# Head 0 of a retention block on x without modulation: scale in the weights, shift as a bias, loads and PSUM banks reordered

### What does this kernel compute?

```python
def rms_norm(x, g):
    return x * lax.rsqrt(jnp.mean(x * x, axis=-1, keepdims=True) + EPS) * g
...
sh_x, sc_x, gt_x = jnp.split(silu(c) @ w_mod + b_mod, 3, axis=-1)
hx = rms_norm(x, norm_g) * (1.0 + sc_x) + sh_x           # per core (2048, 1024)
hc = rms_norm(ctx, norm_g) * (1.0 + sc_c) + sh_c         # (256, 1024), needs k and v alone
q, k, v, z_a, u, v_g, z_b, g_a, g_b = split_columns(hx @ w_in)
qh, kh = axial_rope(q * 256 ** -0.5), axial_rope(k)      # 4 heads of 256
ret = retention_forward(qh, kh, v) + retention_backward(qh, kh, v)   # chunks of 128 tokens
y_a = head_group_norm(ret) * silu(z_a)
y_b = chunk_spatial_gating(u, v_g) * silu(z_b)
merged = sigmoid(g_a) * (y_a @ w_proj_a) + sigmoid(g_b) * (y_b @ w_proj_b)
out = rms_norm(x + gt_x * (merged @ w_out), final_norm_g)
```

### What does the change do?

For the first two blocks of head 0, x is transposed tile by tile and copied, without scale and shift, to `xnT`. Scale is multiplied into copies of head 0's weights (`wkq`, `wz`), and what the shift adds is computed once for each output column (`pe_bias`, 6 groups of 8 matmuls with one column) and added when k and q go through the rotation (rope) and when z goes through its Silu. The modulation's pieces are cut anew: four with all of scale, then four with all of shift; the shift pieces are asked for once x tile 8 has landed, x tiles 8 to 11 once `wm3` has landed, tiles 12 to 17 once `wm7` has. The modulated rows are still made, in SBUF, for v, for k of block 3 and for the later stages. q of blocks 0 and 1 and z of the same tokens wait unshifted in SBUF, brought out of PSUM by ACT. q of blocks 2 and 3 moves into the backward sweep of head 0, in the place of four z products that now run in the lead-in; the rotation of q of blocks 1 to 3 moves there too. The four gate products (`wm8` to `wm11`) move from the backward to the forward sweep of head 0. PSUM banks are assigned anew.

```diff
+    m = Cursor(nc, rtmp_at)
+    wm = [m.take(f"wm{i}", [128, 2, 8, 128], BF16) for i in range(4)] * 2
+    raw = [Cursor(nc, ring_at + 2 * 8192 + 4096 * (1 - i)).take(f"raw{i}", [128, 2, 512], F32) for i in range(2)]
+    m = Cursor(nc, ring_at + 3 * 8192)
+    wkq = m.take("wkq", [128, 2, 8, 256], BF16)
+    wz = m.take("wz", [128, 8, 256], BF16)
+    xnT = Cursor(nc, tb_at).take("xnT", [128, 8, 1024], BF16)
+    wm += [Cursor(nc, ya_at + 8192 + 4096 * (i - 8)).take(f"wm{i}", [128, 2, 8, 128], BF16) for i in range(8, 12)]
 
...
-    rope_units = [(0, 0, "k"), (0, 1, "k"), (0, 0, "q"), (0, 1, "q")] + qk_units[4:]
+    raw_units = [(0, 0, "k"), (0, 0, "q"), (0, 1, "k"), (0, 1, "q")]
+    qk_order = raw_units + [(0, 2, "k"), (0, 3, "k"), (0, 2, "q"), (0, 3, "q")] + qk_units[8:]
+    rope_units = [(0, b, "k") for b in blocks] + [(0, b, "q") for b in (0, 2, 3, 1)] + qk_units[8:]
+    unshifted = raw_units + [(0, 2, "k")]
...
     def v_bank(h, b):
-        return 2 if h == 0 and b == 2 else 0
+        return (6, 0, 6, 0)[b] if h == 0 else 0
...
     def pe_first(pe, kt):
 
-        src = hxd_done if kt in hx_dve[0] else hxa_done
-        pe.wait_ge(src.sem, src[0, kt])
-        if kt < 7:
-            pe_xtk(pe, kt + 1)
+        pe.wait_ge(ab_done.sem, ab_done["weights", kt // 2])
         for b, s in ((0, "k"), (0, "q"), (1, "k")):
             w = 1 if s == "k" else 0
-            if kt == 0 and b == 0:
-                pe.wait_ge(d_wh[w].sem, d_wh[w][0])
             for half in range(2):
-                last = pe.matmul(ps[pair_bank(0, b, s) + half][:], wh[:, w, kt, half * 128:(half + 1) * 128],
-                                 hxT[:, kt, b * 512:(b + 1) * 512], start=(kt == 0), stop=(kt == 7))
+                last = pe.matmul(ps[pair_bank(0, b, s) + half][:], wkq[:, w, kt, half * 128:(half + 1) * 128],
+                                 xnT[:, kt, b * 512:(b + 1) * 512], start=(kt == 0), stop=(kt == 7))
             if kt == 7:
                 last.then_inc(qk_mm.sem, 1)
-
-    def pe_pair0(pe, b, s):
-
-        bank = pair_bank(0, b, s)
-        w = 0 if s == "q" else 1
-        for i in range(2):
-            if s == "k":
-                pe_hx(pe, b, i)
+        pe.matmul(ps[6][:], wkq[:, 0, kt, 0:128], xnT[:, kt, 512:1024], start=(kt == 0), stop=(kt == 7))
+
+    def pe_q1(pe):
+
+        pe.wait_ge(raw_out.sem, raw_out["q0lo"])
+        group(pe, ps[2][:], [(wkq[:, 0, kt, 128:256], xnT[:, kt, 512:1024]) for kt in range(8)]).then_inc(qk_mm.sem, 1)
+
+    def pe_zraw(pe, t):
+
+        dt, tb = divmod(t, 2)
+        if t == 0:
+            pe.wait_ge(ab_done.sem, ab_done["wz"])
+        if t < 3:
+            pe.wait_ge(raw_out.sem, raw_out[("q0hi", "q1lo", "q1hi")[t]])
+        else:
+            pe.wait_ge(xn_done.sem, xn_done[9])
+        group(pe, ps[zraw_bank(t)][:], [(wz[:, kt, dt * 128:(dt + 1) * 128], xnT[:, kt, tb * 512:(tb + 1) * 512])
+                                        for kt in range(8)]).then_inc(z_mm.sem, 1)
+
+    def pe_k2(pe, half):
+
+        if half == 0:
+            pe.wait_ge(xn_done.sem, xn_done[11])
+        last = group(pe, ps[2 + half][:], [(wkq[:, 1, kt, half * 128:(half + 1) * 128], hxT[:, kt, 1024:1536])
+                                           for kt in range(8)])
+        if half == 1:
+            last.then_inc(qk_mm.sem, 1)
+
+    def pe_bias(pe):
+
+        pe.wait_ge(ab_done.sem, ab_done["shift", 7])
+        for i in range(6):
+            w, half = (1, 0, 3)[i // 2], i % 2
+            last = group(pe, ps[7][:, 32 + i:33 + i],
+                         [(wh[:, w, kt, half * 128:(half + 1) * 128], bcb[:, kt:kt + 1]) for kt in range(8)])
+        last.then_inc(mod_mm.sem, 1)
+
...
     def pe_start(pe):
+        for t in range(8):
+            pe_xtk(pe, t)
         pe_mod(pe, 0)
-        pe_xtk(pe, 0)
-        for kt in range(8):
-            if kt < 7:
-                pe_mod(pe, kt + 1)
-            pe_first(pe, kt)
-        pe_pair0(pe, 1, "q")
-        pe_v0(pe, 0)
-        pe_xtr(pe, 2, 0)
-        pe_v0(pe, 1)
-        pe_xtr(pe, 2, 1)
-        pe_pair0(pe, 2, "k")
-        pe_pair0(pe, 2, "q")
-        pe_v0(pe, 2, [0])
-        pe_xtr(pe, 3, 0)
-        pe_xtr(pe, 3, 1)
-        pe_v0(pe, 2, [1])
-        pe_pair0(pe, 3, "k")
-        pe_pair0(pe, 3, "q")
+        pe_first(pe, 0)
+        for j in range(1, 4):
+            pe_mod(pe, j)
+            pe_first(pe, 2 * j - 1)
+            pe_first(pe, 2 * j)
+        pe_first(pe, 7)
+        pe_q1(pe)
+        for t in range(3):
+            pe_zraw(pe, t)
+        pe_mod(pe, 4)
+        pe_xtk(pe, 8)
+        pe_xtk(pe, 9)
+        pe_mod(pe, 5)
+        pe_xtk(pe, 10)
+        pe_xtk(pe, 11)
+        pe_zraw(pe, 3)
+        pe_mod(pe, 6)
+        pe_k2(pe, 0)
+        pe_mod(pe, 7)
+        pe_k2(pe, 1)
+        pe_bias(pe)
+        for b in range(3):
+            pe_v0(pe, b)
+        for t in range(12, 16):
+            pe_xtr(pe, t)
+        pe_k3(pe)
         pe_v0(pe, 3, [0])
-        pe_xtr(pe, 4, 0)
-        pe_xtr(pe, 4, 1)
+        for t in range(16, 18):
+            pe_xtr(pe, t)
         pe_v0(pe, 3, [1])
         pe_ctx0(pe, 0)
         pe_ctx0(pe, 1)
...
                 pe_part(pe, h + 1, 3 + 3 * c + p)
             if c == NT - 1:
                 pe_part(pe, h + 1, 51)
+            if h == 0 and b == 2:
+                pe_mod(pe, c)
...
+    def dve_xn(dve, t):
+
+        dve.wait_ge(xtk_done.sem, xtk_done[t])
+        dst = xnT if t < 8 else hxT
+        dve.tensor_copy(out=dst[:, :, t * 128:(t + 1) * 128],
+                        in_=psb(xtk_bank(t))[:].rearrange("p (a b) -> p a b", a=8)).then_inc(xn_done.sem, 1)
+
+    def dve_scale(dve, j):
 
         dve.wait_ge(mod_mm.sem, mod_mm[j])
-        if j < 8:
-            if j == 0:
-                dve.wait_ge(b1_done.sem, b1_done[0])
-            dve.scalar_tensor_tensor(out=acol[:, :, j], in0=ps[7][:, 4 * j:4 * j + 2], scalar=b1col[:, j:j + 1],
-                                     in1=colv[:, 24 + j:25 + j].broadcast_to([128, 2]), op0=ALU.add, op1=ALU.mult)
-            dve.tensor_scalar(out=bcol[:, :, j], in0=ps[7][:, 4 * j + 2:4 * j + 4], scalar1=colv[:, j:j + 1], scalar2=None,
-                              op0=ALU.add).then_inc(ab_done.sem, 1)
-        else:
-            g = 2 * (j - 8)
-            dve.tensor_tensor(out=gcol[:, g:g + 2],
-                              in0=ps[4 + j % 2][:, 0:4].rearrange("p (a b) -> p a b", a=2)[:, :, 0],
-                              in1=colv[:, 16 + g:18 + g], op=ALU.add).then_inc(ab_done.sem, 1)
-
-    def dve_hx0(dve, kt):
-        dve.wait_ge(xtk_done.sem, xtk_done[kt])
-        dve.wait_ge(ab_done.sem, ab_done[kt])
-        dve.tensor_scalar(out=hxT[:, kt, 0:1024], in0=psb(6)[:], scalar1=acol[:, 0, kt:kt + 1],
+        if j == 0:
+            dve.wait_ge(b1_done.sem, b1_done[0])
+        for kt in (2 * j, 2 * j + 1):
+            last = dve.scalar_tensor_tensor(out=acol[:, :, kt], in0=ps[7][:, 2 * kt:2 * kt + 2],
+                                            scalar=b1col[:, kt:kt + 1],
+                                            in1=colv[:, 24 + kt:25 + kt].broadcast_to([128, 2]), op0=ALU.add,
+                                            op1=ALU.mult)
+        last.then_inc(ab_done.sem, 1)
+        if j == 0:
+            dve.wait_ge(d_wh[1].sem, d_wh[1][0])
+            dve.wait_ge(d_wh[0].sem, d_wh[0][0])
+        dve.wait_ge(ab_done.sem, ab_done["scale", j])
+        for kt in (2 * j, 2 * j + 1):
+            last = dve.tensor_scalar(out=wkq[:, :, kt, :], in0=wh[:, 0:2, kt, :], scalar1=acol[:, 0, kt:kt + 1],
+                                     scalar2=None, op0=ALU.mult)
+        last.then_inc(ab_done.sem, 1)
+
+    def dve_wz(dve):
+
+        dve.wait_ge(d_wh[3].sem, d_wh[3][0])
+        for kt in range(8):
+            last = dve.tensor_scalar(out=wz[:, kt, :], in0=wh[:, 3, kt, :], scalar1=acol[:, 0, kt:kt + 1],
+                                     scalar2=None, op0=ALU.mult)
...
+            last = dve.scalar_tensor_tensor(out=rt[:, half, :], in0=src, scalar=kqz[:, at:at + 1], in1=trig,
+                                            op0=ALU.add, op1=ALU.mult)
...
+        dve_xb(dve, 0)
+        for t in range(1, 8):
             dve_xb(dve, t)
-        dve_ab(dve, 0)
-        dve_hx0(dve, 0)
-        dve_ab(dve, 1)
-        dve_ab(dve, 2)
-        dve_hx0(dve, 2)
+            dve_xn(dve, t - 1)
+        dve_xn(dve, 7)
         dve_masks(dve)
-        dve_ab(dve, 3)
-        dve_ab(dve, 4)
-        dve_hx0(dve, 4)
-        dve_ab(dve, 5)
-        dve_ab(dve, 6)
-        dve_hx0(dve, 6)
-        dve_ab(dve, 7)
+        for j in range(3):
+            dve_scale(dve, j)
+        dve_masks2(dve)
+        dve_scale(dve, 3)
+        dve_wz(dve)
+        dve_xb(dve, 8)
+        dve_xb(dve, 9)
+        dve_shift(dve, 4)
+        dve_rows(dve, 0)
+        dve_xb(dve, 10)
+        dve_xb(dve, 11)
+        dve_xn(dve, 8)
+        dve_xn(dve, 9)
+        dve_shift(dve, 5)
+        dve_rows(dve, 2)
```

(204 more changed lines are left out.)

283 lines of the change are left out of this document (174 added, 109 removed).

### What does the profiler show before the change?

One profiled execution on the slowest core, in us unless ns is written; L12 is line 12 of the kernel. 1 busy time (PEld: TensorE's weight loads), 2 busy tenths in 40 slices (PEclk: granted clock), 3 DMA queues, 4 the chain that ended last, 5 costly groups with the idle time before them and its releaser, 6 DMA issues.

```text
span 822.1 us, 14784 instructions; the slowest of 8 cores (818.7 to 822.1 us)
## 1 busy us (share of the span) xinstructions
PE 772.1 (94%) x4555; PEld 424.8 (52%) x4640; DVE 440.6 (54%) x747; ACT 413.0 (50%) x891; POOL 324.8 (40%) x415
## 2 busy tenths in 40 slices
PE   0488999999999999999999999999999999999997
PEld 0345656775766666655544445544444444444443
DVE  2247767787877879754524659951111111111676
ACT  6487576778667776876536663321111111111444
POOL 5024425842763467056613366524243412211000
PEclk9999999999999999999999999999999999999999
DMA  8999572225214312751057041001334122210596
GB/s 222 171 228 180 93 118 49 40 41 102 40 28 86 70 27 47 123 103 26 16 103 180 1 69 35 1 26 41 89 78 103 60 42 51 52 52 1 185 300 231
DMA packets 50075, 72.11 MB, mean 88 GB/s; under 512 B 36560, under 2 KB 36688, under 8 KB 48592
## 3 DMA queue, kind: packets, MB, share of 16 engines
q0 software_dynamic: 5760, 29.62, 20.9%
q1 hardware_dynamic: 44096, 41.29, 18.9%
q10 hardware_dynamic: 144, 0.26, 0.1%
HBM read 84.00 MB, written 8.40 MB: 112 GB/s over the span
## 4 chain that ended last, share of the span: by engine, by line
PE 88%; DMA 6%; ACT 2%; issue 1%; DVE 1%; POOL 1%; SPq 0%; ACTq 0%; DVEq 0%; POOLq 0%
PE ps L357 60%; PE ps L527 10%; PE ps L668 7%; PE ps L570 7%; DMA sb_wm<-wm 4%; DMA sb_xs<-x 3%; PE ps L587 2%; PE ps L634 2%; PE ps L757 1%; PE ps L469 1%; ACT sb_junk L807 1%; PE ps L418 0%; DVE sb_xb L1137 0%; POOL sb_wm L1474 0%; DVE sb_rtmp L1190 0%
## 5 line engine op out<-in xcount | busy, mean ns | idle before, releaser
L1434 DVE TENSOR_TENSOR sb_sga<-ps,sb_sga 128x512 f32<-128x512 f32 x32 | 22.1, 692 | 178.0 <-ACT sb_sgb L1098 178.0
L357 PE MATMUL ps<-sb_hxT,sb_w4s 128*128 128x512 bf16 x502 | 115.0, 379 | 0.5
L1097 ACT ACTIVATE sb_sga<-ps 128x512 f32<-128x512 f32 x32 | 19.1, 597 | 179.2 <-PE ps L357 179.2
L1633 POOL TENSOR_TENSOR sb_mT<-sb_sga,sb_sgb 128x512 bf16<-128x512 f32 x32 | 40.4, 1262 | 158.1 <-DVE sb_sgb L1435 158.1
L527 PE MATMUL ps<-sb_hxT,sb_wh 128*128 128x512 bf16 x361 | 86.6, 379 | 0.8
L357 PEld LDWEIGHTS ps<-sb_hxT,sb_w4s 128*128 128x128 bf16 x512 | 50.0, 98 | 60.2
L1498 POOL TENSOR_TENSOR sb_qfb<-sb_q,sb_qdec 128x256 bf16<-128x256 bf16 x64 | 43.0, 672 | 79.0 <-DVE sb_kS L1228 57.9
L1484 POOL TENSOR_TENSOR sb_k<-sb_rtmp 128x512 bf16<-128x512 f32 x32 | 41.3, 1309 | 82.6 <-DVE sb_rtmp L1190 82.6
L570 PE MATMUL ps<-sb_hxT,sb_wh 128*128 128x512 bf16 x246 | 62.2, 379 | 0.5
L357 PE MATMUL ps<-sb_wh,sb_hxT 128*128 128x256 bf16 x512 | 61.6, 275 | 0.4
L357 PE MATMUL ps<-sb_yaT,sb_w4s 128*128 128x512 bf16 x251 | 59.9, 379 | 0.3
(11 more groups left out here) (164 smaller groups left out, 1427.3 us busy)
## 6 DMA issues: line engine op xcount, KB each, us to landing
sb_xs<-x SPq DMA_DIRECT2D x32, 512.0 KB, 7.8
sb_wh<-wh POOLq DMA_DIRECT2D x16, 512.0 KB, 9.5
sb_w4s<-w POOLq DMA_DIRECT2D x8, 1024.0 KB, 9.5
y<-sb_xs SPq DMA_DIRECT2D x15, 512.0 KB, 3.8
sb_wm<-wm POOLq DMA_DIRECT2D x12, 512.0 KB, 20.0
sb_wst<-wout SPq DMA_DIRECT2D x8, 512.0 KB, 7.0
sb_wU<-wB POOLq DMA_DIRECT2D x1, 2048.0 KB, 16.6
sb_wV<-wB POOLq DMA_DIRECT2D x1, 2048.0 KB, 15.4
```

The lines of the kernel that those rows point to most:

```text
L357: last = pe.matmul(out, l, r, start=(i == 0), stop=(i == len(pairs) - 1))
L1633: pool.tensor_tensor(out=mT[:, dtile, tb * 512:(tb + 1) * 512], in0=sga[n % 2][:], in1=sgb[n % 2][:], op=ALU.add).then_inc(m_done.sem, 1)
```

### How fast was the old version?

| | us |
|---|---|
| median of 3 runs | 822.46 (821.33 to 822.69) |
| the profiled execution | 823.87 |
| its span, slowest core (2) | 822.1 |
| spans of the 8 cores | 818.7 to 822.1 |
| PE busy | 772.1 (94%) |
| DVE, ACT, POOL busy | 440.6, 413.0, 324.8 |

### Faster or slower?

Change in run time: -0.47%.

| | before | after |
|---|---|---|
| median, us | 822.28 | 818.19 |
| ratio to before | | 0.9953 (0.9939 to 0.9968) |
| span of the slowest core | 822.1 (core 2) | 816.5 (core 1) |
| median of the 8 spans | 819.7 | 815.6 |
| PE, DVE busy | 772.1, 440.6 | 781.3, 455.0 |

The change made the kernel 4 us faster, 0.5%, where 10 were forecast.

The account below looks back on a forecast made before the run. The prediction took TensorE to set the end from the lead-in on, with the lead-in starved by a chain of transfers. Ending it at about 92 us instead of 102.2 gave 822.5 - 10 = 812 us, between 804 and 819.

Parts of the forecast that it names:

- The lead-in was starved by transfers, and earlier x tiles cut that: Head 0's lead-in: TensorE 2.84 of 12 us busy after 22 us; x tile 8 lands at about 46 us, 13 earlier.
- The end of the lead-in at about 92 us: Last context product of head 0: ends at about 92 us instead of 102.2, counted from the bias at 63 us.
- a small stall: Before head 0's backward sweep: a short wait included in the lead-in's end at about 92 us, given no size.
- The gain of the lead-in, 10.2 us: Head 0's lead-in: ends at about 92 us instead of 102.2, entered in the sum as 10 us.
- Whatever shortens the lead-in should reach the end: From head 0's lead-in on: TensorE sets the end, busy 25.79 of 26 us between 102 and 128 us.
- worst case: Head 0's backward sweep: VectorE piles up, k of block 3 is late, chunks wait; 826 us; slower by over 0.2%: 0.06.
- The bias products: Head 0's lead-in: 48 small bias matmuls add about 1.6 us on TensorE.

### Why the prediction had the direction right and the size wrong

The main cause of the outcome: the change starts the context products, the last of the lead-in, 8.3 us earlier (96.03 to 87.69 us, medians of the cores), but in head 0's backward sweep right behind it TensorE now waits 4.5 us for VectorE, which got 12 rotation parts to do there (multiplications of 128x512 that rotate q). That sweep went from 18.28 to 21.22 us, though 1.6 us of products for the modulation's gate had left it for the forward sweep (60.31 to 61.91). 3.8 us reach the later stages, and the kernel went from 822.28 to 818.19 us.

**The lead-in was starved by transfers, and earlier x tiles cut that: right.** The forecast read from the chain of waits that x tile 8 landed at 59.60 us and would come some 13 us earlier. The row is of tile 9; tile 8 landed at 57.1 us on that core, and on the median core it went from 56.2 to 42.2, tile 9 from 58.1 to 45.2. So the step held. Neither half of the change does it alone, as far as was tried. With all x tiles from 8 on asked for earlier in the kernel before, the context came 3.0 us later and the kernel took 0.42% more, since each block of channels of k and q needs its own modulation piece there and the pieces came later (14.0 us of waiting, not 9.1). With the shift pieces ahead of x tile 8 in the changed kernel, and ScalarE's order turned round so that it holds nothing up, the context came at 98.67 us, later than in the kernel before, and the kernel took 0.95% more. Scale folded into the weights leaves TensorE with 96 wide products that need four pieces and the unmodulated x; that work covers the time in which x tile 8 and the shift pieces land, and the order of the loads uses it.

**The end of the lead-in at about 92 us: right, partly by luck.** It came at 92.4 on the slowest core and at 91.3 on the median core (87.69 plus 3.65). Three steps on the way there were off and offset each other (medians of the cores). The last shift piece landed at 61.5 us instead of about 59, so the bias products ended at 65.8 and not at 63. Behind them the forecast had 22.7 us of work, 4 of waiting and a small stall besides; it was 24.4 us of work and 1.1 of waiting.

**The gain of the lead-in, 10.2 us: too large by 1.9.** It was the difference to the one core that was slowest before, in an execution of 823.87 us, 1.4 above the median of its runs. Core 2 started its context products at 98.52 us, the other seven between 95.2 and 97.0. The account by medians is 8.3.

**"Whatever shortens the lead-in should reach the end": this is the step that failed.** It rested on TensorE being busy 25.79 of 26 us in the stretch behind the lead-in, in the kernel before. The change puts 12 rotation parts into just that stretch, on VectorE, which had about 0.33 us free in each chunk of 1.08 us, and a part takes 0.68 us. VectorE then runs without a gap, at 1.25 us a chunk, and TensorE waits for its state steps (the updates of the running state, one in each chunk). With those parts cut to 16 columns the sweep took 17.13 us instead of 21.22 and the kernel 0.9904 of before instead of 0.9953: these parts cost 4 us, most of the distance to the forecast. The forecast had this mechanism, but only in its worst case; its sum holds a small stall before the sweep and nothing for the sweep itself. Rows of the kernel before were enough to price the work: 0.75 us for a state step and 0.68 for a rotation part, less 0.18 of overlap, are 1.25 us against 1.08, or 2.0 us in 12 chunks.

**A part of that isn't work but waiting for GpSimd.** The rotation's additions, which GpSimd makes, moved into the sweep too. With those additions cut to 16 columns, and VectorE's parts whole, the sweep took 19.35 us, 1.9 less; the scaling of the k rows fell from 1.12 to 0.71 us, and the slowest part that reads two tiles of SBUF from 1.38 to 0.74. The other 2.65 us (from 16.7, the sweep without gate products, to 19.35) are VectorE's own work and the waits that are left. The forecast has no such term. The Trainium skill has the rule, in "SBUF — State Buffer", section "Who interferes with whom": a VectorE instruction with two SBUF inputs contends with a GpSimd instruction that reads SBUF, and `tensor_scalar` can too, in its two-port modes. By that rule the parts that read q out of PSUM would be spared, and the trace agrees: they took 0.68 us throughout.

**The gate products: not in the sum.** The four groups of products for the modulation's gate moved from the backward to the forward sweep and were taken as free. In the forward sweep TensorE sets the pace, and they cost their 4 x 0.40 = 1.6 us there. In the backward sweep, which now waits 4.5 us for VectorE, TensorE should have had room for them; that placing wasn't tried.

**The bias products: as forecast.** 48 of them took 1.34 us on TensorE, 1.6 was the estimate.

That 12 instructions more cost time in the sweep holds in the kernel before as well, but at another price: with 12 products of 128x512 added there, the sweep took 1.4 us more. Its gate products held TensorE for 1.6 us, in which VectorE could catch up; that this is the difference is worked out from the rows and not shown by a run.

### What carries over to other kernels?

Before work is moved out of a starved stretch into a full one, count the other engines of the full one, chunk by chunk: busy time of the loop there plus what is moved, against the pace of the engine that leads. A load that is asked for earlier only helps if the engine has work that doesn't need what it delays; here folding the scale gave that work, and each half alone, as tried, lost time. And take the account from the median of the cores, or from the same products on each core, not from the slowest core of one execution.

### What did the runs show of the hardware?

- The same VectorE instruction, with two inputs in SBUF and only 16 columns, took 0.22 us or 0.76 us in one sweep; the long one ended 0.04 us after the addition of GpSimd in which it had started. In the full size it took 0.74 to 1.38 us, and with GpSimd's additions made short all four took 0.74. The rotation parts of 128x512 with one input in PSUM took 0.68 us throughout, beside the same additions. A bf16 `tensor_scalar` of 128x1024 took 0.48 us beside a quiet GpSimd and 1.12 us beside its additions.
- Behind 9.94 us without work, TensorE was granted 0.60 of its clock on average between 54 and 66 us and 0.73 between 66 and 80, that is, part of both stretches at the lower level of 1.2 GHz; without that wait the same core had 1.00 in both. The wait cost more than its own length: on that core TensorE's waits up to the context products grew by 9.1 us (11.5 to 20.6), and the context came 12.75 us later (87.28 to 100.03).
